# The down-projection weights of the experts are issued from ScalarE's DMA queue instead of SyncE's

## The chip, the cores and the metric

The kernel runs on one core of a Trainium2 chip. The metric is the device time of one execution in microseconds (us). All data is float32. A core has TensorE (in the profile PE, with its weight loads as PEld), VectorE (DVE), ScalarE (ACT), GpSimd (POOL) and SyncE (SP), which run their own instruction streams and meet at semaphores. Weights come from HBM through the core's 16 DMA engines; an engine that issues such a transfer does so through its own DMA queue, which the profile lists as q1 for SyncE and q10 for ScalarE.

## The reference

Two layers over 384 tokens (128 context, 256 latent) of width 1024. Each layer has a mixer (convolution, windowed attention, a bidirectional RWKV scan) and then a mixture of 32 experts, of which each token takes two. The change touches only how the weights of the experts arrive. For one expert:

```python
def expert_block(args):
    x_blk, e = args
    hid = jax.nn.silu(x_blk @ w1[e]) * (x_blk @ w3[e])
    return hid @ w2[e]
```

`w1` and `w3` are 1024 x 512 (the up-projection), `w2` is 512 x 1024 (the down-projection); each is 2 MB. All 32 experts are computed in each layer, so 192 MB of them are read per layer.

## The kernel before, in words

Per layer the program runs `mixer_stage` and then `experts_round` (once per 64 tokens that the fullest expert has; here one round per layer). The round goes over 16 pairs of experts. Of a pair, the two experts (j = 0, 1) share every matmul stage: each has 64 token slots, and the two fill the two halves of a PSUM bank. Two banks are used, A and B (`bA`, `bB`). TensorE's order in a round, with the lines of the kernel:

- before the first pair, `gather(0)` and `gather(1)` (line 1535) pick the tokens of pair 0 into banks A and B;
- `up(i)` (line 1557): 32 matmuls with `w1` of the pair into bank A, then 32 with `w3` into bank B. `loaded(i, m, j)` makes TensorE wait for the weights: m is 0 for `w1`, 1 for `w3`, 2 for `w2`;
- `scatter()` (line 1564): the results of the pair before are added into six other banks (not in pair 0);
- `rest(i)`: transposes (lines 1581 and 1585), the gather of the next pair's tokens, first half (1535), then `down(i)` with `w2` (line 1572): 16 matmuls for each half of the output, and the second half of the gather.

ScalarE takes bank A each time (silu at line 1673, copies at 1675, 1668 and 1679), VectorE bank B (1648, 1650, 1652, 1634).

There is one buffer of 2 MB for each of the six weights of a pair: `unit[2 * m + j]`. So the weights of pair i + 1 can be requested only when the matmuls of pair i that read this buffer are through. SyncE does that, in the order of those events: it waits until `w1` of pair i is used up (A_UP) and issues `w1` of pair i + 1 for both j; it waits until `w3` is used up (B_UP) and issues `w3`; it waits until both halves of the down-projection are through (B_DOWN) and issues `w2`. `w1` of pair 0 and `w3` of its first expert (j = 0) are already loaded in the mixer stage; `w3` of its second expert and both `w2` are the first things that SyncE issues in a round. A load arrives as rows: `w1` and `w3` have rows of 512 floats (2 KB), `w2` has rows of 1024 floats (4 KB).

The core of SyncE's program in the round:

```python
for m, j in ((1, 1), (2, 0), (2, 1)):
    load(0, m, j)
with sp.Fori(1, PAIRS) as i:
    for m in range(3):
        if m == 0:
            full_a(sp, i - 1, A_UP)
        else:
            full_b(sp, i - 1, B_UP if m == 1 else B_DOWN)
        for j in range(2):
            load(i, m, j)
```

Of the kernel before, what the change touches and what calls it, by code (L numbers as in the profile page):

```python
# [28 lines left out]
P = 128  # L29
DEPTH = 2  # L30
D = 1024
# [10 lines left out]
N_EXP = N_GROUPS * EPG  # L42
DE = D // 2
FC = DE // P
# [25 lines left out]
def build(nc, a, o):  # L70

    ctx = ExitStack()
    with ctx:
# [5 lines left out]
        def sem(name):  # L79

            if name not in sems:
                sems[name] = ctx.enter_context(nc.semaphore(name))
            return sems[name]
# [121 lines left out]
        unit = [arena[:, i * 4096:(i + 1) * 4096] for i in range(2)]  # L205
# [3 lines left out]
        unit = [arena[:, m_at + i * 4096:m_at + (i + 1) * 4096] for i in (2, 3)] + unit + \  # L209
# [1250 lines left out]
        def experts_round(layer):  # L1460
# [13 lines left out]
            B_UP, B_HT, B_DOWN, B_TOK = 1, 2, 3, 4  # L1474
# [4 lines left out]
            with nc.Block() as block:  # L1479
                def full_a(eng, i, k):  # L1480
                    eng.wait_ge(sem("a_filled"), i * IN_PAIR + (k + 1))

                def full_b(eng, i, k):
                    eng.wait_ge(sem("b_filled"), i * IN_PAIR + (k + 1))
# [7 lines left out]
                def pairs(eng, body):  # L1492

                    with eng.Fori(0, LAST) as i:
                        body(i, False)
                    body(LAST, True)

                @block.sync
                def _(sp):
                    def load(i, m, j):  # L1500
                        name, rows = (("exp_w1", D), ("exp_w3", D), ("exp_w2", DE))[m]
                        src = a[name][bass.ds((layer * N_EXP + i * 2 + j) * rows, rows), :]
                        sp.dma_start(unit[2 * m + j].rearrange("p (c n) -> p c n", c=rows // P),
                                     src.rearrange("(c p) n -> p c n", p=P)).then_inc(sem(f"unit{2 * m + j}"), 16)

                    for m, j in ((1, 1), (2, 0), (2, 1)):
                        load(0, m, j)
                    with sp.Fori(1, PAIRS) as i:
                        for m in range(3):

                            if m == 0:
                                full_a(sp, i - 1, A_UP)
                            else:
                                full_b(sp, i - 1, B_UP if m == 1 else B_DOWN)
                            for j in range(2):
                                load(i, m, j)

                    full_a(sp, LAST, A_UP)
                    for j in range(2):
                        load(0, 0, j)  # L1520
                    full_b(sp, LAST, B_UP)
                    load(0, 1, 0)
                    for u in range(3):
                        sp.wait_ge(sem(f"unit{u}"), 16 * PAIRS)
# [137 lines left out]
                @block.scalar  # L1662
                def _(act):
                    f = nc.scalar.activation

                    def tokens(i, k):
                        full_a(act, i, k)
                        f(Xg[:, 0:4, :, :].rearrange("p c j s -> p c (j s)"),  # L1668
                          bA[:, :].rearrange("p (c s) -> p c s", c=4), ACT.Copy).then_inc(sem("a_emptied"), 1)

                    def body(i, last_pair):
                        full_a(act, i, A_UP)
                        f(sil, bA[:, :], ACT.Silu).then_inc(sem("a_emptied"), 1)  # L1673
                        full_a(act, i, A_WT)
                        f(WselT, bA[:, 0:T], ACT.Copy).then_inc(sem("a_emptied"), 1)  # L1675
                        if not last_pair:
                            tokens(i, A_TOK)
                        full_a(act, i, A_DOWN - 1 if last_pair else A_DOWN)
                        f(yg[:, 0:512], bA[:, :], ACT.Copy).then_inc(sem("a_emptied"), 1)

                    tokens(0, 0)
                    pairs(act, body)

# [180 lines left out]
```

## Time and profile before

| | |
|---|---|
| median of three runs | 2257.11 us (2254.64 to 2258.58) |
| span of the profiled execution, first to last instruction | 2252.2 us |
| median of the runs less that span | 4.9 us |
| instructions in the span | 27802 |
| PE busy / DVE busy / ACT busy / POOL busy | 1994.3 / 644.7 / 397.6 / 125.0 us |
| expert rounds, first matmul to last | 553.2 to 1110.9 us and 1658.9 to 2216.7 us |
| DMA, mean over the span | 225 GB/s, q1 503.0 MB, q10 2.0 MB |

The profile is one execution, and its span is used for differences between stages; what lies outside its first and last instruction is the 4.9 us between it and the median of the runs. The execution's own device time is not recorded apart from these runs. In the lists below an instruction is named by its line, its engine, its operation and what it writes and reads; "arena" is the one large SBUF tensor from which nearly all buffers are cut, weights too, and "bank" is PSUM. "[0.78 <-ACT arena L1668]" means that the engine sat idle for 0.78 us before the row, and what released it.

### The profile page before, as it was taken

Reading aid. Unit: us, or ns where it says so; the run is one execution under the profiler, and the core shown is the slowest. Engines: PE = TensorE matmul, PEld = TensorE weight load, DVE = VectorE, ACT = ScalarE, POOL = GpSimd, SP = SyncE. Lnnn points to the kernel's source line nnn. Section 1 sums busy time; section 2 is a strip of 40 time slices with the busy share of each in tenths; the row PEclk is TensorE's granted clock in tenths of the full one; section 3 lists DMA queues with packets and bytes.
Section 4 is the critical chain, followed back from the end, with each engine's and each line's share of the span. In section 5 each row is a group of like instructions: output and inputs, shape, how many; then the busy total and the mean of one; then the engine's idle time right before and its main releaser. Section 6 shows DMA issues by size and latency. Waiting matters only on the chain. (4 is left out here: it accounts for less than half of the span.)

```text
span 2252.2 us, 27802 instructions
## 1 busy us (share of the span) xinstructions
PE 1994.3 (89%) x11050; PEld 1206.9 (54%) x11050; DVE 644.7 (29%) x1495; ACT 397.6 (18%) x785; POOL 125.0 (6%) x200
## 2 busy tenths in 40 slices
PE   6999788987999999999679997889879999999994
PEld 3556577765445444444345665677554554444442
DVE  3034566543011011110122437664521111111012
ACT  1022343213101011011011223341211101101001
POOL 0002012200000000000000111122000000000000
PEclk8999999997999999999899999999979999999997
DMA  9661000023999999999687410000359999999992
GB/s 299 213 205 38 15 1 1 15 72 134 393 379 360 368 355 364 365 362 364 245 267 225 131 47 1 1 1 27 138 198 394 363 364 361 368 358 363 367 357 112
DMA packets 256452, 506.15 MB, mean 225 GB/s; under 512 B 5104, under 2 KB 84976, under 8 KB 255984
## 3 DMA queue, kind: packets, MB, share of 16 engines
q1 hardware_dynamic: 254208, 502.98, 62.3%
q10 hardware_dynamic: 2160, 2.03, 0.3%
q8 instruction: 54, 0.88, 0.2%
q14 instruction: 30, 0.25, 0.0%
HBM read 502.90 MB, written 2.10 MB: 224 GB/s over the span
## 5 line engine op out<-in xcount | busy, mean ns | idle before, releaser
L1557 PE MATMUL bank<-arena 128*64 128x512 f32 x2048 | 447.0, 594 | 0.0
L1557 PEld LDWEIGHTS bank<-arena 128*64 128x64 f32 x2048 | 143.5, 136 | 279.2 <-issue 275.3
L1572 PE MATMUL bank<-arena 128*64 128x512 f32 x1024 | 226.8, 595 | 22.5 <-ACT arena L1668 20.8
L477 PE MATMUL bank<-arena 128*128 128x385 f32 x704 | 237.1, 493 | 3.7 <-ACT arena L897 3.7
L1535 PE MATMUL bank<-arena 128*128 128x128 f32 x1536 | 191.4, 282 | 45.4 <-DVE arena L1652 23.7
L1535 PEld LDWEIGHTS bank<-arena 128*128 128x128 f32 x1536 | 179.9, 195 | 78.7 <-DVE arena L1652 50.2
L477 PEld LDWEIGHTS bank<-arena 128*128 128x128 f32 x704 | 133.7, 193 | 93.0 <-issue 7.5
L1564 PE MATMUL bank<-arena 128*128 128x384 f32 (+2 forms) x768 | 174.9, 384 | 1.7 <-DVE arena L1652 1.7
L858 POOL TENSOR_TENSOR arena<-arena,const 128x256 f32<-128x256 f32 x168 | 122.9, 755 | 759.1 <-DVE arena L1213 593.2
L1564 PEld LDWEIGHTS bank<-arena 128*128 128x128 f32 x768 | 123.3, 190 | 59.8 <-issue 27.8
L1572 PEld LDWEIGHTS bank<-arena 128*64 128x64 f32 x1024 | 71.6, 135 | 155.7 <-issue 129.0
L1235 DVE TENSOR_TENSOR arena<-arena,bank 128x384 f32<-128x384 f32 x176 | 95.8, 553 | 143.2 <-PE bank L567 111.0
L1648 DVE TENSOR_TENSOR arena<-arena,bank 128x512 f32<-128x512 f32 x32 | 22.0, 686 | 378.5 <-PE bank L1557 378.5
L1652 DVE COPY arena<-bank 128x512 f32<-128x512 f32 x32 | 22.1, 690 | 321.3 <-PE bank L1572 321.3
L567 PE MATMUL bank<-arena 128*128 128x128 f32 x480 | 73.8, 293 | 24.2 <-ACT arena L988 24.2
L425 PE MATMUL bank<-arena 128*32 128x256 f32 x768 | 54.4, 405 | 42.5 <-DMA arena<-in_w_mod 28.0
L664 PE MATMUL bank<-arena 128*128 128x384 f32 x256 | 86.0, 487 | 3.0 <-DVE arena L1392 3.0
L1673 ACT ACTIVATE arena<-bank 128x512 f32<-128x512 f32 x32 | 19.1, 597 | 387.4 <-PE bank L1557 387.4
L569 PE MATMUL bank<-arena 128*128 128x128 f32 x576 | 83.8, 285 | 3.3 <-ACT arena L988 3.3
L552 PE MATMUL bank<-arena 128*128 128x128 f32 x576 | 78.4, 281 | 7.7 <-issue 7.7
L1675 ACT ACTIVATE arena<-bank 128x384 f32<-128x384 f32 x32 | 15.7, 491 | 373.0 <-PE bank L1581 373.0
L552 PEld LDWEIGHTS bank<-arena 128*128 128x128 f32 x576 | 71.9, 194 | 15.7 <-issue 8.4
(246 smaller groups left out, 1868.5 us busy)
## 6 DMA issues: line engine op xcount, KB each, us to landing
arena<-in_exp_w SPq DMA_DIRECT2D x198, 2048.0 KB, 13.3
arena<-in_w_mod SPq DMA_DIRECT2D x48, 1024.0 KB, 6.5
arena<-in_w_in SPq DMA_DIRECT2D x22, 1024.0 KB, 9.9
arena<-in_w_out SPq DMA_DIRECT2D x8, 768.0 KB, 4.4
const<-in_const SPq DMA_DIRECT2D x1, 2213.5 KB, 11.0
arena<-in_w_out SPq DMA_DIRECT2D x2, 1024.0 KB, 4.9
x_sb<-in_xT SPq DMA_DIRECT2D x1, 1536.0 KB, 6.4
out_yT<-arena SPq DMA_DIRECT2D x1, 1536.0 KB, 5.1
```

The costliest lines, as they stand in the source:

```text
L425: last = mm(b[32 * g:32 * g + 32, 0:UC], scond[:, c, :], mod_stream[n % 2][:, c, :], start=(c < 4), stop=(c >= 4))
L477: last = mm(b[:, 0:W - 2], w[:, c, j * P:(j + 1) * P], hT[:, c, 1:W - 1], start=(c == 0), stop=(c == KC - 1))
L552: last = mm(b[:, (i % 3) * P:(i % 3 + 1) * P], Nl[lev % 2][:, i, :], X_[:, i, :] if lev else ident, start=True, stop=True)
L567: last = mm(o_, XT[:, i, :], T1[:, i, :], start=True, stop=True)
L569: last = mm(o_, T1[:, i, :], XT[:, i, :], start=True, stop=True)
L664: last = mm(b[:, 0:T], w[:, c - chunks[0], col:col + P], mixT[:, c, :], start=(c == chunks[0]), stop=(c == chunks[-1]))
L858: ins = g.tensor_tensor(Nl[lev % 2][:, 2 * t:2 * t + 2, :], G[:, t, :, 0, 0, :], m, ALU.mult)
L1235: L.free(tt(x[:, ii, :], x[:, ii, :], b[:, 0:T].rearrange("p (i q) -> p i q", i=3), ALU.add), pr, name, hold=False)
L1535: last = mm(b[:, c * P:(c + 1) * P], h2tok[:, t, (4 * half + c) * P:(4 * half + c + 1) * P], Sel[:, t, :, :].rearrange(js), start=(t == 0) ...
L1557: last = mm(b[HALF[j], :], Xg[:, c, j, :], unit[2 * m + j][:, c * DE:(c + 1) * DE], start=(c == 0), stop=(c == KC - 1))
L1564: mm(bank[bk][:, col:col + n], yg[:, c * P:(c + 1) * P], WselT[:, t0:t0 + n], start=False, stop=True, skip_group_check=True)
L1572: last = mm(b[HALF[j], :], hidT[:, f_, j, :], unit[4 + j][:, lo:lo + 512], start=(f_ == 0), stop=(f_ == FC - 1))
```

## The change

`w2` of both experts of a pair is issued by ScalarE. SyncE keeps `w1` and `w3`. The buffers, the semaphores and the events that each load waits for stay: ScalarE now waits for B_DOWN, behind its copy of the first half of the down-projection, and issues the two loads of the next pair there. In the first pair it issues them at the head of its program of the round.

```diff
                 @block.sync
                 def _(sp):
                     def load(i, m, j):
-                        name, rows = (("exp_w1", D), ("exp_w3", D), ("exp_w2", DE))[m]
+                        name, rows = (("exp_w1", D), ("exp_w3", D))[m]
...
-                    for m, j in ((1, 1), (2, 0), (2, 1)):
-                        load(0, m, j)
+                    load(0, 1, 1)
                     with sp.Fori(1, PAIRS) as i:
-                        for m in range(3):
+                        for m in range(2):
 
                             if m == 0:
                                 full_a(sp, i - 1, A_UP)
                             else:
-                                full_b(sp, i - 1, B_UP if m == 1 else B_DOWN)
+                                full_b(sp, i - 1, B_UP)
                             for j in range(2):
                                 load(i, m, j)
...
+                    def load_down(i):
+                        for j in range(2):
+                            src = a["exp_w2"][bass.ds((layer * N_EXP + i * 2 + j) * DE, DE), :]
+                            act.dma_start(unit[4 + j].rearrange("p (c n) -> p c n", c=FC),
+                                          src.rearrange("(c p) n -> p c n", p=P)).then_inc(sem(f"unit{4 + j}"), 16)
+
                     def body(i, last_pair):
...
                         full_a(act, i, A_DOWN - 1 if last_pair else A_DOWN)
                         f(yg[:, 0:512], bA[:, :], ACT.Copy).then_inc(sem("a_emptied"), 1)
-
+                        if not last_pair:
+                            full_b(act, i, B_DOWN)
+                            load_down(i + 1)
+
+                    load_down(0)
                     tokens(0, 0)
                     pairs(act, body)
```

ScalarE at the head of a round, as one piece of the difference between the two programs (before has -, the changed kernel +; `in_exp_w` is any expert weight in HBM, an ISA row computes or sets a register, and 128x4x1024 is the shape of `w2`):

```order
-L1662 UNCONDITIONAL_BRANCH
-L1668 ACT_TABLE_LOAD
-L1668 ACTIVATE arena<-bank 128x512 [waits a_filled]
+L1763 TENSOR_LOAD rounds_i [waits barrier_Pool_Activation_PE_DVE_SP_release]
+L1764 UNCONDITIONAL_BRANCH
+L1661 UNCONDITIONAL_BRANCH
+L1673 ISA
+L1673 DMA arena<-in_exp_w 128x4x1024
+L1673 ISA
+L1673 DMA arena<-in_exp_w 128x4x1024
+L1667 ACT_TABLE_LOAD
+L1667 ACTIVATE arena<-bank 128x512 [waits a_filled]
```

The two `w2` loads of pair 0 now stand ahead of ScalarE's table load and its first copy, behind no wait but the barrier that opens the round.

ScalarE at the end of its loop over the pairs, behind the copy of the first half of the down-projection:

```order
-L1679 ACTIVATE arena<-bank 128x512 [waits a_filled]
+L1684 ACTIVATE arena<-bank 128x512 [waits a_filled]
+L1673 ISA [waits b_filled]
+L1673 DMA arena<-in_exp_w 128x4x1024
+L1673 ISA
+L1673 DMA arena<-in_exp_w 128x4x1024
 L1494 REGISTER_ALU
 L1494 COMPARE_AND_BRANCH
```

One wait on bank B and two loads have come in between the copy and the branch back to the head of the loop.

SyncE at the head of a round and in its loop (128x8x512 is the shape of `w1` and `w3`):

```order
 L1503 ISA
 L1503 DMA arena<-in_exp_w 128x8x512
-L1503 ISA
-L1503 DMA arena<-in_exp_w 128x4x1024
-L1503 ISA
-L1503 DMA arena<-in_exp_w 128x4x1024
-L1508 UNCONDITIONAL_BRANCH
-L1508 ISA
+L1507 UNCONDITIONAL_BRANCH
+L1507 ISA
```

SyncE's first load of the round, `w3` of the second expert, keeps its place; the two `w2` loads that stood behind it in the same queue are gone.

## Rows read from the trace of the kernel before

**Rows 1.** The head of the page.

```profile
span 2252.2 us, 27802 instructions
```

**Rows 2.** TensorE's waits in the first expert round: total us, times, longest.

```profile
PE bank L1535 <- DVE arena L1652: 11.9, 15, 0.8
PE bank L1572 <- ACT arena L1668: 10.4, 15, 0.8
```

**Rows 3.** SyncE's expert loads, line 1503: who waited for them, and landing times.

```profile
who waited for it (us, times):
...
DMA to landing us min/median/max: 7.8/13.3/20.2
```

**Rows 4.** TensorE, two pairs in a settled stretch (start us, us).

```profile
729.13 13.97 PE L1557 MATMUL bank<-arena 128*64 128x512 f32 x64
...
763.87 6.67 PE L1557 MATMUL bank<-arena 128*64 128x512 f32 x30
```

**Rows 5.** SyncE's first and third load of the first round: issue, and us to landing.

```profile
552.80 0.40 SPq L1503 DMA_DIRECT2D arena<-in_exp_w  x1
...
arena<-in_exp_w SPq DMA_DIRECT2D x1, 2048.0 KB, 8.9
...
554.02 0.37 SPq L1503 DMA_DIRECT2D arena<-in_exp_w  x1
...
arena<-in_exp_w SPq DMA_DIRECT2D x1, 2048.0 KB, 18.7
```

**Rows 6.** TensorE, pair 0 and the start of pair 1, first round.

```profile
560.57 13.97 PE L1557 MATMUL bank<-arena 128*64 128x512 f32 x64
574.47 0.55 PE L1581 MATMUL bank<-const,arena 128*128 128x128 f32 x3
...
590.20 13.97 PE L1557 MATMUL bank<-arena 128*64 128x512 f32 x64
```

**Rows 7.** SyncE's DMA issue at 708.88 and 725.65 us, and each load's us to landing.

```profile
708.88 3.91 SPq L1503 DMA_DIRECT2D arena<-in_exp_w  x1
...
arena<-in_exp_w SPq DMA_DIRECT2D x1, 2048.0 KB, 18.5
...
725.65 0.37 SPq L1503 DMA_DIRECT2D arena<-in_exp_w  x1
```

**Rows 8.** ScalarE between two pairs of a settled stretch.

```profile
722.69 1.28 ACT L1673 ACT_TABLE_LOAD   x1
736.29 0.60 ACT L1673 ACTIVATE arena<-bank 128x512 f32<-128x512 f32 x1 [12.31 <-PE bank L1557]
```

**Rows 9.** DMA queues in 1126.0 to 1126.5 us: packets, MB, share of engines.

```profile
q10 hardware_dynamic: 64, 0.12, 68.4%
q1 hardware_dynamic: 63, 0.06, 37.9%
```

**Rows 10.** Second round: TensorE's first up-projection, SyncE's third load, us to landing.

```profile
1666.39 13.97 PE L1557 MATMUL bank<-arena 128*64 128x512 f32 x64
...
1659.80 0.37 SPq L1503 DMA_DIRECT2D arena<-in_exp_w  x1
...
arena<-in_exp_w SPq DMA_DIRECT2D x1, 2048.0 KB, 18.9
```

**Rows 11.** TensorE, the wait ahead of that stretch.

```profile
366.54 1.65 PE L567 MATMUL bank<-arena 128*128 128x128 f32 x6 [2.94 <-ACT arena L988]
```

**Rows 12.** TensorE's line 567 in 365.9 to 372.7 and 372.8 to 378.0 us: busy, PEclk.

```profile
365.90:372.70 6.80, 3.14 (x12) 2.75 (x12) 0.50 0.00 0
372.80:378.00 5.20, 1.77 (x12) 1.50 (x12) 1.00 0.00 0
```

**Rows 13.** Last load of pair 1's up-projection (issue, us to landing), first `w2` load.

```profile
575.05 4.52 SPq L1503 DMA_DIRECT2D arena<-in_exp_w  x1
...
arena<-in_exp_w SPq DMA_DIRECT2D x1, 2048.0 KB, 19.2
...
586.71 0.37 SPq L1503 DMA_DIRECT2D arena<-in_exp_w  x1
```

## The prediction

> **What bounds the kernel now.** I read the page's head for the span of 2252.2 us [rows 1], then TensorE's waits in an expert round [rows 2]: the reader is to see that the largest are 0.8 us each, once a pair, for ScalarE and VectorE to empty a bank. Nobody waits for an expert weight: the loads of line 1503 took up to 20.2 us to land, and the list of who waited for them is empty [rows 3]. A settled pair takes 763.87 - 729.13 = 34.74 us [rows 4]; so TensorE's own work with its short bank waits sets the time of the expert stages, pair after pair, and nothing that makes a load land earlier can shorten them. A stall of TensorE there, on the other hand, is paid in full.
>
> How near is a stall? Next I read the first loads of a round, one by one. The first, `w3` of the second expert, landed at 552.80 + 8.9 = 561.7 us, the third at 554.02 + 18.7 = 572.7 [rows 5]. So the two `w2` behind it, 4.19 MB, took 11.0 us, or 381 GB/s, and the 12.6 MB of a pair would take 33.0 us of its 34.74: the DMA engines have little room. TensorE began the up-projection of pair 0 at 560.57; half of its 13.97 us is the work with `w1`, so it wants both `w3` at 567.55 [rows 6]. The second one had landed 5.9 us before. It has this margin because `w3` stood first in the one queue; pair 1, whose margin is smaller still, comes below.
>
> **The change, part by part.**
>
> Settled pairs: 0. Before, the second `w3` of the next pair landed at 708.88 + 18.5 = 727.4 us, and `w2` was issued at 725.65 [rows 7]; it is wanted at 729.13 + 6.98 = 736.1. On two queues at most the last 1.7 us of that `w3` are shared with `w2`. Even stretched to three times (the ratio is worked out below) it lands at 730.8, 5.3 us ahead of its use. `w1` is issued later than `w2` and is wanted a pair later. The same 12.6 MB are asked for at the same events.
>
> ScalarE's queue of instructions in a settled pair: 0. The new wait stands behind the copy of bank A, and behind it stand two issues (0.37 us each [rows 7], about 0.2 us of registers before each), the table load of 1.28 us and silu. Bank B is full at about 725.6, so the issues end at 726.8 and the table load at 728.1; silu started at 736.29, when TensorE released it [rows 8]. 8.2 us are left. Were both issues to block as long as the slower of those rows, 3.91 us, the table load would end at about 735.2, still ahead. Without this cover VectorE's line 1648, which wants silu's result, would be late next, and then TensorE's transposes; I give it nothing. Removing the two issues from SyncE frees a queue in which nothing stood behind them: 0.
>
> Head of a round: the term that decides. SyncE still issues `w3` of the second expert at about 552.8, but ScalarE now issues both `w2` at the same time, on its own queue. How do two queues share an engine? The trace has a place where both are full: at 1126.0 to 1126.5 q10 moved 64 packets and q1 63, while q10 moved 0.12 MB and q1 0.06 [rows 9]. The packets alternate one for one, and the queue with the larger packets gets the larger share of the bytes. Here `w3` is 1024 packets of 2 KB and the two `w2` are 1024 packets of 4 KB. One for one, both streams end together, when all 6.3 MB have landed, at about 572.7 us [rows 5]; `w3` gets a third of the bandwidth. TensorE wants it at 567.55 [rows 6]: a stall of up to 5.1 us. The second round has 1659.80 + 18.9 = 1678.7 against 1666.39 + 6.98 = 1673.4, up to 5.3 us [rows 10]. From below: each of the 16 DMA engines has 64 packets of either size, 4 KB ones at 11.0 / 64 = 0.17 us and 2 KB ones at half that. Were `w3` served alone for 1.5 us, the time of four issues, 17 of its 64 packets would be through with no partner, and it would land 17 x 0.17 = 2.9 us earlier: a stall of 2.2. ScalarE has as few instructions ahead of its loads as SyncE, so I go near the top: 4.4 and 4.6 us, together 9.0 (bounds 4.4 and 10.4).
>
> The Trainium skill, "DMA: Bandwidth & Descriptors", section on queues, rings and completion order, says that a DMA engine goes round robin over the queues that have work, a packet at a time, a packet there being a bundle of several descriptors. By this rule the shares would be as in the row, one for one, and the trace agrees with its 64 against 63; the sum stays.
>
> The clock: TensorE would stand idle for over 4 us in a stretch where it never did. In the mixer a wait of 2.94 us [rows 11] was followed by a granted clock of 0.50, the 1.2 GHz level, for 6.8 us; 12 matmuls of line 567 took 3.14 us there and 1.77 after it [rows 12]. A stall here may therefore cost once more: nothing if the clock stays up, and at most half of 6.8 us, 3.4, if all of such a stretch falls on busy TensorE. Some of it will fall on the stall itself; I take 1.5 for each round, 3.0 together (bounds 0 and 6.8).
>
> Pair 1, the other tight place: its second `w3` landed at 575.05 + 19.2 = 594.3, and it is wanted at 590.20 + 6.98 = 597.2; `w2` was issued at 586.71 [rows 6, 13]. The shortest landing of a load is 7.8 us [rows 3] and 2.1 MB take 5.5 of them, so its packets start 2.3 us after the issue, here at 589.0: the two queues would overlap for 5.3 us. But if TensorE has stalled by 5.9 us in pair 0, `w2` starts at 594.9, while the DMA engines, busy all along, bring `w3` as early as before: it is through. The first stall pays for this one: 0. If the first is only 2.2 us, `w2` starts at 591.2, the last 3.1 us of `w3` become 9.3, and it lands at 600.5 against 599.4: 1.1 us more. Any first stall leaves at least some 3.0 us for both, so the lower bound is 6.0 and not 4.4.
>
> Sum: 9.0 + 3.0 = 12.0 us. On the profiled span of 2252.2 that is 2264.2; with the 4.9 us by which the median of the runs exceeds the span, 2269.1. I say 2269. Bounds: 6.0 + 0 and 10.4 + 6.8, so 2263 to 2274.
>
> **Rivals.**
>
> *The transfer is hidden anyway* (not slower). The engines serve SyncE's `w3` ahead of the `w2` that are asked for at the same time, in pair 0 and in pair 1: the order of before, 2257. For it: the margin of 5.9 us. Against it: the alternation [rows 9], though those packets are smaller than these. It decides if `w3` gets more than four fifths of the engines' time while both queues are full: 2.1 MB then take 5.5 / 0.8 = 6.9 us, and `w3` lands at 563.1, and pair 1's at 589.0 + 6.6 = 595.6. 0.13. The same page of the Trainium skill, in its section on issuing engines not being separate DMA queues, says that issuing from several engines saves only the sequencer's time of issue; by this the change would do nothing at all, and the time would be 2257. No run here shows it yet.
>
> *Shared by bytes.* `w3` lands when 4.2 MB have moved, at 552.80 + 8.9 + 5.5 = 567.2 us, just in time for 567.55. Then pair 1 decides: the 5.3 us doubled end at 599.6 against 597.2, 2.4 us per round: 2262. Against it: the bytes there stand two to one [rows 9]. 0.10.
>
> *More stalls than these*: two streams at once lower the total rate from 381 GB/s by over 5%, so that 12.6 MB no longer fit into 34.74 us; every pair would pay. At 360 GB/s it would be 35.0 us a pair, 0.26 x 15 x 2 = 7.8 us more: 2277. Against it: in settled pairs the queues hardly overlap. 0.05.
>
> *Faster*: only if TensorE waited for something that moved. The loads it waits for are none, so it would have to be the shorter SyncE program between the stages; not worth 4.5 us. 0.03.
>
> **How the numbers follow.** Forecast 0.70, hidden 0.13, by bytes 0.10, more stalls 0.04, faster 0.03. 0.2% of the time is 4.5 us, about what a measurement of this kernel can tell. No change holds the hidden case, half of the one by bytes, whose 4.8 us stand on that edge, and 0.02 of the forecast: 0.20. Faster is 0.03, slower the rest, 0.77. The forecast's own range is 2263 to 2274. To leave out no more than 2 in 10 it is extended over the case by bytes to the edge of the hidden one, and a little upward: 2257 to 2275.
>
> **What would show it.** Right: among TensorE's waits one of 4 to 5 us per round for an expert weight, before the second half of pair 0's up-projection, from about 567.6 us; the landing of SyncE's first load of a round at 16 to 19 us instead of 8.9; q10 with 64 loads; a granted clock below 1.0 right after; settled pairs still 34.74 us. Wrong: that landing under 14 us, a wait of TensorE on weights in pairs 3 to 15, or silu starting late.

## The result

| | before | changed |
|---|---|---|
| median (lowest to highest), four runs each | 2255.88 us (2253.47 to 2258.58) | 2269.05 us (2266.71 to 2271.3) |
| ratio to before, 95% interval | | 1.0053 (1.004 to 1.0066) |
| span of the profiled execution | 2252.2 us | 2267.5 us |

The change costs 13.2 us between the medians. A fourth run of the kernel before, 2253.47 us, has come to the three that stand ahead of the prediction; it lowers that median from 2257.11 to 2255.88 us. The head of the page after it, its DMA queues, the line of the up-projection (now 1556) and the two kinds of expert loads:

```profile
span 2267.5 us, 27772 instructions
...
q1 hardware_dynamic: 220416, 368.76, 46.1%
q10 hardware_dynamic: 35952, 136.26, 15.9%
...
L1556 PE MATMUL bank<-arena 128*64 128x512 f32 x2048 | 452.2, 599 | 8.1 <-DMA arena<-in_exp_w 8.1
...
arena<-in_exp_w SPq DMA_DIRECT2D x134, 2048.0 KB, 14.2
arena<-in_exp_w ACTq DMA_DIRECT2D x64, 2048.0 KB, 11.0
```

The reader is to see one new thing in the list of lines: 8.1 us in which TensorE waits for an expert weight, where nobody had waited for one [rows 3]. It is two waits, one in each round, both in pair 0 between the halves of the up-projection. These are TensorE's rows in the first and in the second round (start us, us):

```profile
561.25 7.11 PE L1556 MATMUL bank<-arena 128*64 128x512 f32 x32
572.20 8.78 PE L1556 MATMUL bank<-arena 128*64 128x512 f32 x32 [3.85 <-DMA arena<-in_exp_w]
...
596.63 13.97 PE L1556 MATMUL bank<-arena 128*64 128x512 f32 x64
```

```profile
1674.58 7.10 PE L1556 MATMUL bank<-arena 128*64 128x512 f32 x32
1685.98 10.04 PE L1556 MATMUL bank<-arena 128*64 128x512 f32 x32 [4.30 <-DMA arena<-in_exp_w]
```

Before, the 64 matmuls of pair 0 were one row of 13.97 us [rows 6]. Now there is a stall of 3.85 and 4.30 us, and the second half, which took 7 us, takes 8.78 and 10.04. From the start of the first half to the end of the second it is 19.73 and 21.44 us, 5.76 and 7.47 more than 13.97, together 13.2. The third row is pair 1: whole again. A settled pair goes on as before, 839.77 - 805.03 = 34.74 us:

```profile
805.03 13.97 PE L1556 MATMUL bank<-arena 128*64 128x512 f32 x64
...
839.77 13.97 PE L1556 MATMUL bank<-arena 128*64 128x512 f32 x64
```

ScalarE's own instructions are not late in a settled pair either. Its two loads, its table load and silu:

```profile
732.18 0.94 ACTq L1673 DMA_DIRECT2D arena<-in_exp_w  x2
733.45 1.28 ACT L1678 ACT_TABLE_LOAD   x1 [4.34 <-issue]
742.72 0.60 ACT L1678 ACTIVATE arena<-bank 128x512 f32<-128x512 f32 x1 [7.99 <-PE bank L1556]
```

The table load now stands behind the two issues and is through at 734.7 us; silu starts 8.0 us later, when TensorE releases it.

Why is the weight late? These are ScalarE's first `w2` and SyncE's `w3` with their times to landing, in the first round (issue row, then landing row):

```profile
552.22 0.40 ACTq L1673 DMA_DIRECT2D arena<-in_exp_w  x1
...
arena<-in_exp_w ACTq DMA_DIRECT2D x1, 2048.0 KB, 9.7
...
552.56 0.40 SPq L1503 DMA_DIRECT2D arena<-in_exp_w  x1
...
arena<-in_exp_w SPq DMA_DIRECT2D x1, 2048.0 KB, 19.6
```

`w3` took 19.6 us to land instead of 8.9 [rows 5] and was there at 572.2, where TensorE went on. The queues in 553.0 to 555.9 us and in 557 to 560 us (packets, MB, share of the engines):

```profile
q10 hardware_dynamic: 170, 0.70, 79.4%
...
q10 hardware_dynamic: 205, 0.84, 69.5%
q1 hardware_dynamic: 200, 0.41, 35.0%
```

In the first stretch ScalarE's queue moved 170 packets and SyncE's none, though its load was issued only 0.34 us later. In the second both are full: 205 packets against 200, 0.84 MB against 0.41, so the packets are shared one for one and the bytes two to one, as in [rows 9]. The granted clock around the two stalls (stretch, its length, PE and PEld busy, DVE, ACT, POOL, PEclk, DMA share, GB/s):

```profile
568.40:572.10 3.70, 0.00 (x0) 0.00 (x0) 0.00 (x0) 0.60 (x1) 0.00 (x0) 1.00 0.87 287
572.40:575.80 3.40, 3.40 (x10) 0.98 (x8) 0.00 (x0) 0.00 (x0) 0.00 (x0) 0.50 1.02 395
575.90:580.90 5.00, 5.00 (x24) 1.44 (x20) 0.00 (x0) 0.00 (x0) 0.00 (x0) 1.00 1.04 382
...
1685.20:1691.90 6.70, 5.92 (x14) 1.72 (x16) 0.00 (x0) 0.00 (x0) 0.00 (x0) 0.50 1.01 345
```

TensorE is idle for the first of these stretches; then the clock is at 0.50, the 1.2 GHz level, for 3.4 us in the first round and 6.7 in the second, of which TensorE is busy for 5.92. The matmuls behind the stall come slower for just that long.

### The profile page after: what moved, and what is told of

Its sections match the earlier page's. It is cut to its first block and busy times, and to the rows that moved or that the text cites. A ratio compares the mean times of both kernels' runs of the same rounds, so it can differ in the third digit from the quotient of the medians.

```text
span 2267.5 us, 27772 instructions
## 1 busy us (share of the span) xinstructions
PE 2001.5 (88%) x11050; PEld 1209.1 (53%) x11050; DVE 645.2 (28%) x1495; ACT 397.1 (18%) x785; POOL 125.2 (6%) x200
## 5 line engine op out<-in xcount | busy, mean ns | idle before, releaser
L1534 PEld LDWEIGHTS bank<-arena 128*128 128x128 f32 x1536 | 181.1, 196 | 78.7 <-DVE arena L1651 50.2
L477 PEld LDWEIGHTS bank<-arena 128*128 128x128 f32 x704 | 132.9, 192 | 92.4 <-issue 6.5
L1563 PEld LDWEIGHTS bank<-arena 128*128 128x128 f32 x768 | 123.4, 191 | 59.7 <-issue 27.8
L552 PEld LDWEIGHTS bank<-arena 128*128 128x128 f32 x576 | 73.1, 197 | 16.9 <-issue 9.7
L567 PEld LDWEIGHTS bank<-arena 128*128 128x128 f32 x480 | 64.2, 203 | 27.6 <-ACT arena L988 27.4
```

What stands on the lines that cost most here:

```text
L477: last = mm(b[:, 0:W - 2], w[:, c, j * P:(j + 1) * P], hT[:, c, 1:W - 1], start=(c == 0), stop=(c == KC - 1))
L552: last = mm(b[:, (i % 3) * P:(i % 3 + 1) * P], Nl[lev % 2][:, i, :], X_[:, i, :] if lev else ident, start=True, stop=True)
L567: last = mm(o_, XT[:, i, :], T1[:, i, :], start=True, stop=True)
L1534: last = mm(b[:, c * P:(c + 1) * P], h2tok[:, t, (4 * half + c) * P:(4 * half + c + 1) * P], Sel[:, t, :, :].rearrange(js), start=(t == 0) ...
L1563: mm(bank[bk][:, col:col + n], yg[:, c * P:(c + 1) * P], WselT[:, t0:t0 + n], start=False, stop=True, skip_group_check=True)
```

## The experiments

The first four ran beside the kernel before on one chip (e1 to e4), e5 by itself, the last four together (e6 to e9); each ratio is to before, in runs on the same chip, where the median of before was 2257.32 us (e1 to e4), 2257.44 (e5) and 2256.68 (e6 to e9). The edits of e1 to e4 and e8 are shown against the changed kernel, those of e5 and e7 against the kernel before, and that of e6 against e2; lines left out are marked by three dots.

| | median, us | ratio, 95% interval |
|---|---|---|
| e1 only the loop's `w2` on ScalarE | 2272.01 | 1.007 (1.0057 to 1.0084) |
| e2 only the head's `w2` on ScalarE | 2271.42 | 1.0064 (1.0051 to 1.0078) |
| e3 changed kernel, `w2` in rows of 2 KB | 2259.68 | 1.0014 (1.0005 to 1.0023) |
| e4 changed kernel, filler in the stall | 2267.71 | 1.0041 (1.0028 to 1.0055) |
| e5 `w2` on ScalarE from pair 3 on | 2258.23 | 1.0005 (0.9996 to 1.0014) |
| e6 head's `w2` on ScalarE, behind its copy | 2256.56 | 1.0004 (0.9995 to 1.0013) |
| e7 head's `w3` on ScalarE | 2258.6 | 1.001 (1.0001 to 1.0019) |
| e8 one of the head's two `w2` on ScalarE | 2256.86 | 1.0 (0.9991 to 1.0009) |
| e9 the changed kernel again | 2270.3 | 1.0062 (1.0048 to 1.0075) |

**e2: the head alone.** SyncE's loop loads all three kinds again; ScalarE keeps `load_down(0)`.

```diff
...
-                        for m in range(2):
+                        for m in range(3):
...
-                        if not last_pair:
-                            full_b(act, i, B_DOWN)
-                            load_down(i + 1)
```

> The other part undone: the w2 loads of pair 0 are issued by ScalarE, those of pairs 1 to 15 by SyncE. Theory: the same stall of about 4 us at the head of each round and the half clock behind it, nothing else: 2269 us, equal to the changed kernel. Rival (the loss comes from 15 pairs of loads on ScalarE, its added wait and its later silu): 2257 us.

The median is 2271.42 us, a ratio of 1.0064, whose interval overlaps the changed kernel's. Two of the 32 moved loads of a round make the whole loss. TensorE's two waits are these:

```profile
572.58 9.41 PE L1556 MATMUL bank<-arena 128*64 128x512 f32 x32 [4.77 <-DMA arena<-in_exp_w]
...
1687.63 9.96 PE L1556 MATMUL bank<-arena 128*64 128x512 f32 x32 [4.47 <-DMA arena<-in_exp_w]
```

**e5: the settled pairs alone.** SyncE loads `w2` for pairs 0, 1 and 2, ScalarE for 3 to 15.

```diff
-                    load(0, 1, 1)
-                    with sp.Fori(1, PAIRS) as i:
+                    for m, j in ((1, 1), (2, 0), (2, 1)):
+                        load(0, m, j)
+                    for i in (1, 2):
+                        turn(i, 3)
+                    with sp.Fori(3, PAIRS) as i:
+                        turn(i, 2)
...
+                    body(0, False, False)
+                    body(1, False, False)
+                    with act.Fori(2, LAST) as i:
+                        body(i, False)
```

(`turn(i, n)` is the body of SyncE's loop with n kinds of weight; the last argument of `body` leaves ScalarE's loads out.)

> ScalarE issues the w2 loads of pairs 3 to 15, SyncE those of pairs 0 to 2 (26 of the 32 loads of a round are moved). Theory: in settled pairs w2 is asked for when w3 is all but through, so nothing is late: 2256 us, no difference from before the change. Rival (each pair pays something for the wait and the issues on ScalarE, or for two queues): 26 of 32 of the loss, 2267 us.

The ratio is 1.0005, with an interval that holds 1 and leaves room for some 3 us. The 26 loads of a round from pair 3 on, with ScalarE's wait for bank B ahead of them, cost nothing that can be measured. Its loads in the trace:

```profile
arena<-in_exp_w ACTq DMA_DIRECT2D x52, 2048.0 KB, 10.6
```

Of the later table load e5 says nothing: with its first two pairs written out, the trace has 2 table loads in the first round instead of 16, and none in the loop. That the later one is harmless is read from the changed kernel's own trace, above.

**e1: the loop alone.** The head goes back to SyncE, pairs 1 to 15 stay on ScalarE.

```diff
...
-                    load(0, 1, 1)
+                    for m, j in ((1, 1), (2, 0), (2, 1)):
+                        load(0, m, j)
...
-                    load_down(0)
```

> The changed kernel with one part undone: the two w2 loads of pair 0 go back to SyncE's queue behind w3; those of pairs 1 to 15 stay on ScalarE's. Theory (the two queues alternate packet for packet, and the w3 of the second expert is late where 4 KB packets of w2 stand against it): pair 0 has no stall, but then nothing delays the w2 of pair 1. Its packets start at about 589.0 us, when w3 has some 62 of 64 packets per DMA engine to go; each waits for a 4 KB packet of 0.17 us, so w3 lands at 594.3 + 10.5 = 604.8 against 597.2: a stall of 7.6 us in pair 1, with about 2 us of clock, twice: 2275 us, slower than the changed kernel although less of the change is in it. Rival (the loss is a matter of the head of the round alone): as before the change, 2256 us.

The median is 2272.01 us. The stall has moved to pair 1, as the theory has it: the rival, that the loss belongs to the head, falls. But the wait is 3.75 us in the first round and 5.02 in the second, not 7.6 (the second row is cut off by the end of its window, at x4 of 32):

```profile
601.97 8.78 PE L1557 MATMUL bank<-arena 128*64 128x512 f32 x32 [3.75 <-DMA arena<-in_exp_w]
...
1718.54 1.78 PE L1557 MATMUL bank<-arena 128*64 128x512 f32 x4 [5.02 <-DMA arena<-in_exp_w]
```

ScalarE's issue (here line 1674), and the queues in 588.0 to 591.5 and in 592 to 596 us (the profile's shares can come out a little over 100%):

```profile
587.82 0.40 ACTq L1674 DMA_DIRECT2D arena<-in_exp_w  x1
...
q1 hardware_dynamic: 675, 1.35, 104.8%
...
q10 hardware_dynamic: 260, 1.06, 67.8%
q1 hardware_dynamic: 261, 0.53, 34.9%
```

From the issue at 587.82 to 591.5 no packet of q10 was seen: with the engines full of `w3`, the second queue came in at least 3.7 us after its issue, where I had put 2.3. Once it is in, it is one for one again, 260 against 261, at two to one in bytes.

**e3: packets of one size.** The `w2` loads are cut into column halves, so their rows are 2 KB.

```diff
+                            for lo in (0, 512):
+                                act.dma_start(unit[4 + j].rearrange("p (c n) -> p c n", c=FC)[:, :, lo:lo + 512],
+                                              src.rearrange("(c p) n -> p c n", p=P)[:, :, lo:lo + 512])\
+                                    .then_inc(sem(f"unit{4 + j}"), 16)
```

(A `w2` buffer thus gets two transfers of 1 MB, and TensorE waits for both. ScalarE makes four issues at a time instead of two.)

> The changed kernel, but each w2 load is two transfers of 1 MB with rows of 2 KB, so that both queues have packets of one size. Theory (one packet for one packet): both queues now get the same bytes. The w3 of pair 0 lands when 4.2 MB have moved, at 567 to 568.5 us, against a need at 567.6 to 568.3: 0 to 1 us of stall. In pair 1 the last 5.3 us of w3 are doubled, to 599.6 against 597.2: 2.4 us. With little idle time the clock stays up: 5 us in all, 2261 us (2257.5 to 2264). Rival (SyncE's queue loses to ScalarE's whatever the packets, or its load is late because the total rate falls): a first landing of about 19 us as now, 2269 us.

The median is 2259.68 us, a ratio of 1.0014 (1.0005 to 1.0023), with the same queues and the same bytes as the changed kernel. The queues in 561 to 564 us, and the landing of `w3`:

```profile
q10 hardware_dynamic: 292, 0.60, 51.8%
q1 hardware_dynamic: 291, 0.60, 51.3%
...
arena<-in_exp_w SPq DMA_DIRECT2D x1, 2048.0 KB, 16.7
```

292 packets against 291, and now 0.60 MB against 0.60. The stalls of pair 0 are 1.57 and 1.93 us, more than the 0 to 1 expected, and pair 1 has none, where 2.4 was expected: its `w2`, issued at 589.84 us, had no packet before 593.0, a late start like that in e1, and by then `w3` was nearly through.

**e8: half of the packets against `w3`.** Only the first expert's `w2` of pair 0 is on ScalarE's queue; the loop is SyncE's.

```diff
                     load(0, 1, 1)
+                    load(0, 2, 1)
...
-                        for j in range(2):
+                        for j in range(1):
...
```

> At the head only one of the two w2 loads is on ScalarE's queue, the other stands behind w3 on SyncE's; pairs 1 to 15 load w2 from SyncE's. Theory (each 4 KB packet that stands against w3 delays it by 0.17 us per DMA engine): 32 packets instead of 64, so w3 lands 5.5 us earlier than with both, at 567 instead of 572.5, just at the need: 0 to 1 us of stall and no half clock, 2257 to 2259 us. Rival (two queues in use at all make w3 late): 2269 to 2271 us.

The ratio is 1.0, and there is no wait for a weight. `w3` landed after 14.6 us, 5.0 before the changed kernel's 19.6:

```profile
arena<-in_exp_w SPq DMA_DIRECT2D x1, 2048.0 KB, 14.6
```

That is 32 packets fewer against it on each DMA engine, at 0.16 us each. It was there at 569.8 us, where TensorE, which began pair 0 at 563.89 in this execution, wanted it at 570.9: about 1 us to spare. Two queues in use at once do no harm by themselves.

**e6: the same loads, 6 us later.** As e2, but ScalarE issues the head's `w2` after its first copy.

```diff
-                    load_down(0)
                     tokens(0, 0)
+                    load_down(0)
```

> Only the head is moved to ScalarE (pairs 1 to 15 load w2 from SyncE's queue), and there the two w2 loads of pair 0 stand behind ScalarE's first copy, which ended at 559.1 us, 6 us later than in the changed kernel. Theory (w3 is late because 4 KB packets of w2 stand against it): w3's packets are nearly all through by then, it lands at about 562 us as before the change, w2 lands at 573 to 575 against a need at 579.5, and the time is that of before, 2257 us. Rival (a load on ScalarE's queue costs something at the head wherever it stands): 2265 us or more.

The ratio is 1.0004, with an interval that holds 1; `w3` lands after 8.5 us.

**e7: who is issued first.** `w3` of the head on ScalarE's queue, every `w2` on SyncE's.

```diff
-                    for m, j in ((1, 1), (2, 0), (2, 1)):
+                    for m, j in ((2, 0), (2, 1)):
...
+                    act.dma_start(unit[3].rearrange("p (c n) -> p c n", c=KC),
+                                  a["exp_w3"][bass.ds((layer * N_EXP + 1) * D, D), :]
+                                  .rearrange("(c p) n -> p c n", p=P)).then_inc(sem("unit3"), 16)
```

> The queues of the head exchanged: w3 of pair 0 is issued by ScalarE, w2 of all pairs by SyncE, all at the start of the round. In the changed kernel's trace w2 was issued 0.34 us ahead of w3, but its packets came 3 us ahead (553.0 against 556.0 us). Theory A (the load that is issued first has the engines alone for some 3 us): now w3 has that lead; some 20 to 28 of its 64 packets go alone, it lands at 566 to 568 us against 567.6, and the stall is 0 to 1 us: 2257 to 2260 us. Theory B (the queues alternate from the start, or SyncE's queue is the stronger one): w3 lands at 571 or 572 as in the changed kernel, 2269 to 2271 us.

The ratio is 1.001 (1.0001 to 1.0019). `w3` was issued at 555.37 us and `w2` at 555.68; in 556.0 to 558.9 the queues moved

```profile
q10 hardware_dynamic: 239, 0.49, 72.5%
```

and nothing on q1. So the lead of some 3 us went this time to `w3`, and it cuts the stalls to 0.5 and 1.0 us. Theory B falls in both its forms: the queues do not alternate from the start, and SyncE's queue is not the stronger one. Theory A is not shown in full, because here too the load issued first, by 0.3 us, was the one on ScalarE's queue, as in every trace where both queues got a load within a microsecond. That it is the order of issue that counts, and not ScalarE's queue, has only e1 to speak for it: there SyncE's queue had the engines, and ScalarE's came in late. `w3` took 16.0 us to land, closer to the need than I had it.

**e4: work in place of the stall.** This is the changed kernel with five matmuls of constants, the filler, ahead of the wait; their result is overwritten.

```diff
+                                if m and j and isinstance(i, int) and i == 0:
+                                    for _ in range(5):
+                                        mm(bB[:, :], ident, const[:, 0:512], start=True, stop=True)
                                 loaded(i, m, j)
```

> The changed kernel with work added: in pair 0, ahead of its wait for w3, TensorE makes five 128x128x512 matmuls of constants into bank B, which the real ones overwrite (about 0.85 us each, 4.3 us in all). The loads are untouched. Theory (the idle time makes the clock fall, and the second half of the up-projection then takes 8.8 and 10.0 us instead of 7.0): the fillers stand where the stall stood, the clock stays at its upper level, and 1.8 + 3.1 us come back: 2264 us. Rival (the half clock there has another cause): 2269 us.

The median is 2267.71 us, a ratio of 1.0041, against 1.0064 for e2 on the same chip, which has the same stall without filler: 3.7 us less by the medians, though the two intervals still overlap by 0.0004. TensorE in the filler and in the second half of the up-projection:

```profile
569.90:574.20 4.30, 4.30 (x10) 1.71 (x10) 0.00 (x0) 0.60 (x1) 0.00 (x0) 1.00 0.97 332
574.30:581.20 6.90, 6.90 (x33) 2.19 (x32) 0.00 (x0) 0.00 (x0) 0.00 (x0) 1.00 1.02 372
```

(The profile has two rows for each of these float32 matmuls, so the five fillers are x10. It is the same in the up-projection: the 32 of each half are 16 calls in the kernel.) The clock stays at 1.00, and the second half takes 7.09 us in both rounds. That idle time brings the half clock is shown by the trace; what it is worth is less sure. From the start of pair 0's first half to the end of its second, both rounds together, e4 takes 9.8 us more than twice 13.97 and e2 14.9, which is 5.1 apart; between the medians it was 3.7, over runs that spread by 5.

**e9: the changed kernel again,** with no edit.

> The changed kernel itself, on the same chip as the three above, for comparison: 2269 us.

The median is 2270.3 us, a ratio of 1.0062; its stalls in the trace are 5.5 and 5.2 us. With 3.85 and 4.30 in the first profile and 4.77 and 4.47 in e2 the stall is 3.9 to 5.5 us from one execution to the next.

## Why the prediction was right

*What bounds the kernel* held: with nothing late, the round takes what it took, and every stall is paid in full.

*Settled pairs and ScalarE's own instructions, 0*: shown by e5 (26 of 32 loads moved, 1.0005) and, with the table load in its later place, by the changed kernel's period of 34.74 us and by silu, which starts when TensorE releases it, 8.0 us after the table load; the prediction had 8.2.

*The head, 9.0 us with bounds of 4.4 and 10.4*: 3.85 + 4.30 = 8.15 in the profile of the changed kernel, 9.2 in e2 and 10.7 in e9, just over the upper bound. That this is the place is shown by e2, that the cause is the `w2` packets standing against `w3` by e6 (later: gone), e8 (half of them: gone) and e3 (half the bytes per packet: 1.57 and 1.93 us). That two full queues move as many packets each is counted in three traces: 205 to 200, 260 to 261, 292 to 291. The Trainium skill, "DMA: Bandwidth & Descriptors", section on queues, rings and completion order, has the engines go round robin over the queues, a bundle of several descriptors at a time; these counts agree with equal turns, and do not tell how many are served in one turn. Its section on issuing engines not being separate DMA queues, by which only the time of issue would be saved, gave 2257 us, and the measurement decides against that reading: the engines' total rate was not the matter (the last of the three loads landed at 572.2 us, before at 572.7), but the order in which they landed, and with it `w3`, which took 10.7 us longer.

One step had it only half: I let both streams start together. They did not; `w2` led by some 3 us (e7 gives that lead to `w3`). It made little difference, because the 64 packets that each DMA engine has of `w3` still met all but the first dozen of its 64 of `w2` (170 packets on 16 engines in the first stretch), and the end of all three loads is where `w3` ends in either case.

*Pair 1, 0 behind a stall in pair 0*: right, and the reason given, that the first stall pays for it, is borne out by e1, where without a first stall pair 1 has one. Its size was off: 3.75 and 5.02 us measured against 7.6 expected in e1, since a queue that joins busy engines came in 3.7 us or more after the issue and not 2.3. For the same reason the lower bound of 6.0 us was too firm. An estimate with 3.7 in place of 2.3: `w2` starts at 590.4, the last 3.85 us of `w3` become 11.6, and it lands at 602.0 against 597.2, a stall of 4.8 that is gone once pair 0 has stalled by 1.6. The bound had a slip besides: by the prediction's own working a first stall of 2.6 us is enough to free pair 1, so that the least of both is 2.6 a round and not some 3.0. (In e3, with 2 KB packets, first stalls of 1.57 and 1.93 went with none in pair 1.)

*The clock, 3.0 us with bounds of 0 and 6.8*: mis-sized. The second half took 8.78 and 10.04 us against 7.09 at full clock in e4: 1.7 + 2.95 = 4.6 us in the trace, 1.6 more than the term, which more than offsets the 0.9 that the stall term was too large. Their sum is 8.15 + 4.6 = 12.8, and pair 0 as a whole is 13.2 us longer, as much as the medians differ.

*The signs* that it named came: the wait in pair 0, q10 with 64 expert loads, a lower clock behind the stall, settled pairs of 34.74 us; only the landing of `w3`, 19.6 us, lies just over its 16 to 19.

*The sum.* That 2269 was met to a tenth is luck. The change was put at 12.0 us and measured at 13.2, and the median it was added to, 2257.11, came out 1.2 lower with the fourth run; the two offset each other. The place, the way and the range are no luck. In the chances, "more stalls" stands once at 0.05 and once at 0.04; nothing hangs on it.

*The spans* differ by 15.3 us, 2.1 more than pair 0 explains: pair 0 starts 0.7 us later in the first round, another 1.8 are added up to pair 0 of the second, and 0.4 are gained back behind it. No experiment was made on that part, but kernels that take as long as before have it too: from pair 0 of the first round to that of the second it is 1105.8 us before, 1105.5 in e6 and 1109.2 in e8, and 1107.6 in the changed kernel without the 5.76 of its pair 0. So it varies from one execution to the next.

## What to carry to other kernels

Before a load is moved to a second queue, ask which load it stood behind and why: the one queue was also a priority, and here it let the most urgent 2 MB go first. With two full queues each moved as many packets as the other, so the queue with the longer rows took the larger share (0.84 MB against 0.41 here); an urgent load in short rows loses most. If loads must be on two queues, issue the urgent one first (in e7, by 0.3 us and on ScalarE's queue, 0.5 and 1.0 us of stall were left), or hold the other back until it is through (e6), or let no more packets stand against it than its margin allows (e8).

## What the runs showed of the hardware

- A load issued 0.3 us ahead of another on the other queue moved its packets alone for some 3 us (170 and 0 packets in the changed kernel, 239 and 0 in e7). In both the one ahead was on ScalarE's queue; no run has SyncE's ahead by as little.
- A queue that joins while the other one has the engines full starts late: no packet in the 3.7 us behind the issue (e1), where a load on free engines has its first within about a microsecond (issue at 552.22, packets counted from 553.0). In e6, where the other load was about to end, it was about 2 us (issue at 558.68, first packet behind 560.5).
- While both queues were full they moved one packet for one, of 4 KB against 2 KB (205 to 200, 260 to 261) as of 2 KB against 2 KB (292 to 291).
- A stall of 3.8 to 5.5 us in an otherwise dense stretch of TensorE went each time with a granted clock of 0.50, for 3.4 or 6.7 us, which began between 2.8 us before its end and 0.7 us behind it (changed kernel, e1, e2, e9, two stalls each); the stalls of 1.57 and 1.93 us in e3 brought none.
